# Memory tokens and sliding mask fetched ahead of the convolution's chunks, gate chunks first on VectorE, and four reorderings behind the sparse attention

### What is the reference?

```python
u = rms(x, norm_mix)
(dq, dckv, iq, ik, iw, sq, sk, sv, zz, xbc, dt, gates) = split(u @ w_in)
y_dsa = dsa_mixer(...) @ w_br_dsa      # indexer, top 256 keys of 1024, multi-query attention
y_swa = swa_mixer(sq, sk, sv) @ w_br_swa   # sliding window of two chunks of 64, with sinks
y_ssm = mamba2_mixer(zz, xbc, dt, ...) @ w_br_ssm   # causal conv of 4 taps, chunked scan, gated norm
merged = sum(sigmoid(g_i) * y_i)
x = x + merged @ w_out
x = x + cross_attention(rms(x, norm_xa), rms(mem, norm_mem))   # 256 memory tokens, 4 heads
x = x + swiglu(rms(x, norm_ffn))                               # 2816 hidden
```

### What was edited?

The memory tokens get a place of their own, `mtok` (it shares its space with `mL`, which is written later), and the sliding mask `swm` too. Both are fetched ahead of chunk 23 (`xbc1`); of the mask only the last 256 columns. The whole `bar` is fetched ahead of gate1. GpSimd then masks `swm` itself, and `bar` in a function of its own at gate0's place. VectorE does all chunks that `rest_past("gate2")` names before `sqs`, chunks 54 and 55 before the first `b_max`, and chunks 56 and 57 and the second memory gain after it. Behind the sparse attention: two `weigh` come before a chunk, two after it, and the off products last; `turn_keys` moves one chunk later; a semaphore `mv_first` marks the end of the first token tile's products of mem2 and mem3, and `xv`'s first half waits for that alone; one chunk less stands before the queries' gain.

```diff
@@ -187,7 +187,11 @@
         tri, after, cmask = sb("tri", [P, P]), sb("after", [P, P]), sb("cmask", [P, P])
         pcol, rowp, live = sb("pcol", [P, P]), sb("rowp", [P, 4 * HEADS]), sb("live", [P, NB])
         small = sb("small", [P, 320])
+        g = ExitStack()
+        mtok = sb("mtok", [P, MT, D], F32, g)
+        g.close()
         mL = sb("mL", [P, MT, KT, P], F32R)
+        swm = sb("swm", [P, 2 * P])
         counted, steps = sb("counted", [P, S]), sb("steps", [P, 30], I32)
         wraw = sb("wraw", [P, N_RAW, WORDS])
         wH, wL = sb("wH", [P, N_SPLIT, WORDS], F32R), sb("wL", [P, N_SPLIT, WORDS], F32R)
@@ -237,7 +241,7 @@
         pT, y_tok = sb("pT", [P, 2, S], F32, g), sb("y_tok", [P, D], F32, g)
         g1 = ExitStack()
         gates = sb("gates", [P, 3 * D], F32, g1)
-        s_tok, swm = sb("s_tok", [P, D], F32, g1), sb("swm", [P, 2 * P], F32, g1)
+        s_tok = sb("s_tok", [P, D], F32, g1)
         bar, scr = sb("bar", [P, S], F32, g1), sb("scr", [P, 512], F32, g1)
         skh, skl = sb("skh", [P, 2, 2 * P], F32R, g1), sb("skl", [P, 2, 2 * P], F32R, g1)
         g2 = ExitStack()
@@ -283,6 +287,7 @@
         ck_t, ck_cp, kv_pe, kv_rs, kv_out = (sem(x) for x in ("ck_t", "ck_cp", "kv_pe", "kv_rs", "kv_out"))
         ik, dt_s = sem("ik"), sem("dt_s")
         ix_pe, ix_relu, ix_acc = sem("ix_pe"), sem("ix_relu"), sem("ix_acc")
+        mv_first = sem("mv_first")
         tk_set, tk_sum, tk_mag, tk_val, masked, swm_s = (sem(x) for x in ("tk_set", "tk_sum", "tk_mag", "tk_val", "masked", "swm_s"))
         cv_first, cv_tap, cv_out, x_t, x_w, x_own, bt_cp, xs, xs_cp, bc_out = (
             sem(x) for x in ("cv_first", "cv_tap", "cv_out", "x_t", "x_w", "x_own", "bt_cp", "xs", "xs_cp", "bc_out"))
@@ -486,10 +491,11 @@
                 if c == tiles["sq1"][0] + 1:
 
                     done(sp, f"xbc{XBC_ORDER[-1]}")
-                    sp.dma_start(xv[:, 0, :], ap["mem"][0, 0:P, :]).then_inc(m_in, 16)
-                if c == tiles["sq1"][0] + 2:
-                    sp.dma_start(xv[:, 1, :], ap["mem"][0, P:2 * P, :]).then_inc(m_in, 16)
-                if c == tiles["sq1"][0] + 3:
+                if c == tiles[f"xbc{XBC_ORDER[5]}"][0]:
+                    for m in range(MT):
+                        sp.dma_start(mtok[:, m, :], ap["mem"][0, m * P:(m + 1) * P, :]).then_inc(m_in, 16)
+                    sp.dma_start(swm[:, :], ap["bar"][0, S - 2 * P:S].partition_broadcast(P)).then_inc(m_in, 16)
+                if c == tiles["gate1"][0]:
                     sp.dma_start(bar[:, :], ap["bar"][0].partition_broadcast(P)).then_inc(s_bar2, 16)
                 if c == tiles["mem1"][0]:
 
@@ -590,10 +596,8 @@
                 for half in range(2):
                     pool.tensor_tensor(by_head[:, :, :, half * HD:(half + 1) * HD], skr,
                                        wide(by(sm_(N_SK, 4), 2), [P, 2, 2, HD]), ALU.mult).then_inc(qk_sc, 1)
-                pool.wait_ge(s_bar2, 16)
-                pool.memset(bar[0:CHUNK, S - CHUNK:S], BARRED).then_inc(masked, 1)
-                pool.wait_ge(masked, 1)
-                pool.tensor_copy(swm[:, :], bar[:, S - 2 * P:S]).then_inc(swm_s, 1)
+                pool.wait_ge(m_in, 16 * (MT + 1))
+                pool.memset(swm[0:CHUNK, 2 * P - CHUNK:2 * P], BARRED).then_inc(swm_s, 1)
                 pool.wait_ge(swm_s, 1)
                 pool.memset(swm[:, 0:CHUNK], BARRED).then_inc(swm_s, 1)
                 pool.wait_ge(swm_s, 2)
@@ -604,6 +608,11 @@
                 pool.tensor_scalar(sm_(N_SQ, HEADS), sm_(N_SQ, HEADS), AT_SCALE, None, ALU.mult).then_inc(qk_sc, 1)
                 pool.tensor_scalar(sm_(N_Q, HEADS), sm_(N_Q, HEADS), AT_SCALE, None, ALU.mult).then_inc(qk_sc, 1)
 
+            def sparse_mask():
+
+                pool.wait_ge(s_bar2, 16)
+                pool.memset(bar[0:CHUNK, S - CHUNK:S], BARRED).then_inc(masked, 1)
+
             def memory_rest(m):
                 pool.wait_ge(m_hi, m + 1)
                 pool.tensor_tensor(flat(mL[:, m, :, :]), mem_g[:, m, :], flat(mH[:, m, :, :]).bitcast(F32), ALU.subtract)\
@@ -624,7 +633,7 @@
 
 
             besides = {tiles[f"xbc{XBC_ORDER[2]}"][0]: own_norms, tiles[f"xbc{XBC_ORDER[4]}"][0]: own_scaled, tiles[f"xbc{XBC_ORDER[4]}"][0] + 1: threshold,
-                       tiles["z0"][0]: sliding_mask, tiles["swa0"][0]: own_x, tiles["dsa0"][0]: own_skip, c_sparse + N_SPLIT + 2: lambda: memory_rest(0), c_sparse + N_SPLIT + 4: lambda: memory_rest(1)}
+                       tiles["z0"][0]: sliding_mask, tiles["gate0"][0]: sparse_mask, tiles["swa0"][0]: own_x, tiles["dsa0"][0]: own_skip, c_sparse + N_SPLIT + 2: lambda: memory_rest(0), c_sparse + N_SPLIT + 4: lambda: memory_rest(1)}
             for c in range(n_chunks):
                 if c in besides:
                     besides[c]()
@@ -876,15 +885,15 @@
             read_out(pe, "sq0", "sq1")
             pe.wait_ge(xs_cp, GROUPS)
             turn_row(banks(6), s_tok).then_inc(p_t, 1)
-            pe.wait_ge(m_in, 16 * MT)
+            pe.wait_ge(m_in, 16 * (MT + 1))
             pe.wait_ge(p_lo, 1)
-            turn_row(banks(4), xv[:, 0, :]).then_inc(m_tr, 1)
+            turn_row(banks(4), mtok[:, 0, :]).then_inc(m_tr, 1)
             pe.wait_ge(qk_sc, 2)
             pe.wait_ge(p_lo, 3)
             turn_row(ps[:, 2, :], scr, 4).then_inc(p_t, 1)
             gemm("gate3")
             pe.wait_ge(p_lo, 5)
-            turn_row(banks(6), xv[:, 1, :]).then_inc(m_tr, 1)
+            turn_row(banks(6), mtok[:, 1, :]).then_inc(m_tr, 1)
 
             def memory(i, dst, between):
 
@@ -901,6 +910,8 @@
                         mm(dst[m], mH[:, m, k, :], w, start=(k == 0), stop=False)
                         mm(dst[m], mH[:, m, k, :], wl, start=False, stop=False)
                         last = mm(dst[m], mL[:, m, k, :], w, start=False, stop=(k == KT - 1))
+                        if i >= 2 and m == 0 and k == KT - 1:
+                            last.then_inc(mv_first, 1)
                     last.then_inc(w_used, 1)
 
 
@@ -1106,7 +1117,7 @@
             def memory_values(i, between):
                 memory(i, (bank_of(f"mem{i}a"), bank_of(f"mem{i}b")), between)
 
-            memory_values(2, {1: turn_tokens, 2: turn_keys})
+            memory_values(2, {1: turn_tokens, 3: turn_keys})
             gemm("xq0", **from_set(5))
             gemm("xq1", **from_set(5))
             memory_values(3, {2: turn_queries, 3: cross_scores})
@@ -1471,9 +1482,9 @@
                     m = u // 2 - 1
                     act.wait_ge(b_s, PAIRS)
                     act.wait_ge(m_g, MT)
-                    act.wait_ge(m_in, 16 * MT)
+                    act.wait_ge(m_in, 16 * (MT + 1))
                     act.wait_ge(tk_val, 8)
-                    act.activation(counted[:, :], xv[:, m, :], ACT.Square, accum_out=sm_(MSS + m)).then_inc(m_ss, 1)
+                    act.activation(counted[:, :], mtok[:, m, :], ACT.Square, accum_out=sm_(MSS + m)).then_inc(m_ss, 1)
                     act.activation(flat(mH[:, m, :, :]), mem_g[:, m, :], ACT.Copy).then_inc(m_hi, 1)
 
             act.wait_ge(m_ss, MT)
@@ -1540,8 +1551,11 @@
             round_past("mem2", 3)
             rounded_set(5)
             round_past("mem2")
-            done(act, "mem2")
             for m in range(MT):
+                if m:
+                    done(act, "mem2")
+                else:
+                    act.wait_ge(mv_first, 1)
                 act.activation(xv[:, m, 0:512], bank_of(f"mem2{'ab'[m]}"), ACT.Copy, scale=sm_(MRS + m)).then_inc(free[m], 1)
 
             for i in range(2):
@@ -1826,7 +1840,7 @@
             rest_past("sq1", 1)
             sliding_squares()
             rest_past("sq1")
-            rest_past("gate2", 2)
+            rest_past("gate2")
             dve.wait_ge(p_hi, 3)
             other_half(banks(6), PAIRS, sqs, SQ, p_lo)
 
@@ -1835,12 +1849,8 @@
                 dve.tensor_tensor(by(mem_g[:, m, :], KT), by(banks((4, 6)[m]), KT), wide(pcol[:, MEM:MEM + KT], [P, KT, P]), ALU.mult)\
                     .then_inc(m_g, 1)
 
-            rest_past("gate2")
             key_rest(4, flat(skh[:, :, :]), flat(skl[:, :, :]), ps[:, 2, :], SK)
             memory_gain(0)
-            rest_past("gate3")
-            memory_gain(1)
-
 
             def b_max(u):
                 dve.wait_ge(b_s, u + 1)
@@ -1858,8 +1868,12 @@
 
             dve.wait_ge(swm_s, 3)
             dve.wait_ge(qk_sc, 5)
+            rest_past("gate3", 2)
             for u in range(PAIRS):
                 b_max(u)
+                if u == 0:
+                    rest_past("gate3")
+                    memory_gain(1)
                 rest_chunks(c_sliding + u + AHEAD)
 
             dve.wait_ge(tk_val, 8)
@@ -1975,12 +1989,14 @@
             rest_past("dsa0", 3)
 
             dve.wait_ge(d_st, 1)
+            weigh(0)
+            weigh(1)
+            rest_past("dsa0", 2)
+            weigh(2)
+            weigh(3)
             for g in range(GROUPS):
```

(10 more changed lines are left out.)

### Where does the old version spend its time?

One profiled execution on the slowest core, in us unless ns is written; L12 is line 12 of the kernel. 1 busy time (PEld: TensorE's weight loads), 2 busy tenths in 40 slices (PEclk: granted clock), 3 DMA queues, 4 the chain that ended last, 5 costly groups with the idle time before them and its releaser, 6 DMA issues.

```text
span 636.0 us, 8420 instructions; the slowest of 8 cores (628.2 to 636.0 us)
## 1 busy us (share of the span) xinstructions
PE 600.1 (94%) x3167; PEld 507.3 (80%) x3167; DVE 457.7 (72%) x531; ACT 414.3 (65%) x589; POOL 65.3 (10%) x168
## 2 busy tenths in 40 slices
PE   7989999999999999769989999999999989999996
PEld 6989987888888888559788888787867777788885
DVE  3785788543545597797757664799798848899994
ACT  5775565877756257848666554668565536988882
...
DMA  8844663211011039975222330467999846999970
GB/s 237 286 133 111 199 198 92 75 60 40 33 34 44 27 107 267 323 239 167 92 94 100 100 131 3 145 215 250 316 280 338 298 178 220 322 340 319 326 289 33
DMA packets 31704, 112.29 MB, mean 177 GB/s; under 512 B 3760, under 2 KB 4144, under 8 KB 31664
## 3 DMA queue, kind: packets, MB, share of 16 engines
...
...
## 4 chain that ended last, share of the span: by engine, by line
PE 72%; DVE 15%; DMA 5%; ACT 4%; issue 3%; SPq 0%; DVEq 0%; ACTq 0%
PE ps L647 22%; DVE wL L1615 7%; PE ps L672 6%; PE ps L826 6%; PE ps L827 6%; PE ps L828 6%; PE ps L987 4%; DMA wraw<-in_wstream 3%; PE ps L692 2%; PE ps L694 2%; PE ps L693 2%; PE ps L1157 2%; PE ps L1159 2%; PE ps L1158 2%; PE ps L850 1%
## 5 line engine op out<-in xcount | busy, mean ns | idle before, releaser
L1615 DVE TENSOR_TENSOR wL<-wraw,wH 128x1024 fp32r<-128x1024 f32 x145 | 177.5, 1255 | 16.2 <-ACT wH L1186 13.7
L1186 ACT ACTIVATE wH<-wraw 128x1024 fp32r<-128x1024 f32 x151 | 155.6, 1053 | 30.3 <-PE ps L647 13.4
L1781 DVE SCALAR_TENSOR_TENSOR acc<-ps,pcol,acc 128x1023 f32<-128x1023 f32 (+5 forms) x36 | 41.3, 1148 | 59.4 <-ACT acc L1288 58.6
L826 PE MATMUL ps<-uH,wH 128*128 128x512 f32 x160 | 64.2, 401 | 0.6 <-DVE sc L1730 0.6
L828 PE MATMUL ps<-uH,wL 128*128 128x512 f32 x160 | 63.3, 395 | 0.0
L827 PE MATMUL ps<-uL,wH 128*128 128x512 f32 x160 | 63.2, 395 | 0.0
L647 PE MATMUL ps<-wH,a0H 128*128 128x512 f32 x128 | 53.0, 414 | 8.6 <-DVE wL L1615 8.0
L647 PE MATMUL ps<-wH,a1H 128*128 128x512 f32 (+1 forms) x144 | 56.7, 394 | 2.2 <-ACT xv L1545 0.8
L1615 DVE TENSOR_TENSOR wL<-wffn,wH 128x1024 fp32r<-128x1024 f32 x45 | 52.8, 1221 | 5.5 <-ACT wH L1186 4.1
L647 PE MATMUL ps<-wH,a1L 128*128 128x512 f32 (+1 forms) x144 | 55.3, 384 | 0.0
L647 PE MATMUL ps<-wL,a1H 128*128 128x512 f32 (+1 forms) x144 | 55.3, 384 | 0.0
...
## 6 DMA issues: line engine op xcount, KB each, us to landing
...
```

Of the source, the lines that this page charges most:

```text
L826: mm(dst, w, uH[:, b0:b1, k, :], start=(k == 0), stop=False)
L1186: act.activation(hi, src, ACT.Copy).then_inc(w_hi, 1)
L1615: dve.tensor_tensor(lo, src, hi.bitcast(F32), ALU.subtract).then_inc(w_lo_d, 1)
L1781: dve.scalar_tensor_tensor(out=acc[:, t % 2, a + back:S], in0=conv_out(t)[:, 0:S - a - back], scalar=col(CW + tap * XC + j), in1=acc[:, t ...
```

### What were the times without the change?

| | |
|---|---|
| median of three runs | 638.39 us (637.16 to 639.01) |
| the profiled execution | 637.87 us |
| span of its slowest core | 636.0 us |
| spans of the eight cores | 628.2 to 636.0 us |
| TensorE, VectorE, ScalarE, GpSimd busy | 94%, 72%, 65%, 10% of the span |
| moved by DMA | 112.29 MB, 177 GB/s in the mean |

### Did it help?

Faster: a run takes 1.7% less time than it did.

The kernel after took 626.73 us in the median (638.39 before; 637.17 for the kernel before measured beside it). The ratio to the kernel before is 0.9825, 95% interval 0.9807 to 0.9843. The forecast was 625.7 us, range 620.5 to 631.0. On the 638.39 us from which the forecast started, the ratio makes 627.2 us: 11.2 us gained where 12.7 were forecast.

The account below looks back on a forecast made before the run. VectorE's list of work was taken to bound the stretch from 250.62 us to the sliding attention, by about 1 us. The sum 636.0 - 9.7 - 3.0 = 623.3 us of span gave a forecast of 625.7 us, range 620.5 to 631.0.

Parts of the forecast that it names:

- Stage, 9.7 us: sq1 to the sliding attention: with transfers moved and VectorE reordered, the second turn starts at 280.4 instead of 290.10 us.
- B: sq1 to gate3: transfers still pace this stretch, 2.6 us come back, 628.3 us; chance 0.13.
- F: Before the memory turn: a late landing of chunk 53 holds sqs, 2.68 us come back, 628.4 us; chance 0.08.
- E: Convolution: early transfers in front of xbc1 hold it beyond its 20 us of slack, 640 us; chance 0.03.
- the 1.5 us that the prediction set beside it: Stage: by the 358 GB/s rule TensorE would lose 0.09 us on each of 16 chunks; left out of the sum.
- Weighing, 0 us: Behind the sparse attention: weighing before the off products only moves TensorE's wait to dsa1's third chunk; bounds 0 to 0.4 us.
- Tail, 3.0 us: mem2 to the scores: three TensorE pauses go, 2.2 us, plus 0.8 for slow matmuls behind them; bounds 0 and 3.4.
- So all three go, 2.2 us: TensorE's pauses for the scaled keys (0.73), xv ahead of xq0 (0.78) and the queries' gain (0.68) all vanish.
- Rival C: Tail doesn't give its 3.0 us, as VectorE or a late xq or mem3 chunk becomes the wait: 628.7 us; chance 0.12.
- Clock, 0 us: Whole kernel: the forecast's sum holds no term for a change in TensorE's granted clock.
- rival D: From 320 us: the half-speed stretch, 3.4 us lost, may not come or may fall in slack: 622.3 us; chance 0.14.
- the 12.7 us of the sum: Whole span: 9.7 us up to the sliding attention's second turn and 3.0 us behind the sparse attention.

Follow-up runs that it names:

- fetch_only: Kernel before with only the transfers moved (memory tokens and sliding mask ahead of xbc1, large mask ahead of gate1): ratio 0.9942, 3.7 us under it.
- order_only: Kernel before with only VectorE's new order (gate3 chunks before sqs, first maximum before chunks 56, 57 and second gain): ratio 0.9927, 4.7 us gained.
- gain_first: Kernel after with the second memory gain and second maximum ahead of chunk 57 on VectorE: ratio 0.9837 to the kernel before.
- no_weigh: Kernel after with the off products in front of the weighing again: ratio 0.9819 to the kernel before.
- chunks_first: Kernel after with low parts ahead of the y, gate and merge operations in VectorE's list: ratio 0.9840 to the kernel before.
- round_first: Kernel after with ScalarE rounding chunks dsa0.3 and dsa1.0 before the last exponential of the decays: 624.47 us, ratio 0.9796 to the kernel before.
- tail_only: Kernel before with only the four reorderings behind the sparse attention: ratio 0.9990.
- early_late: Kernel after with the six early FFN chunks issued between the xo chunks instead of from mem2's third chunk on: ratio 0.9814 to the kernel before.

### Why the prediction held, and where it missed

**Stage, 9.7 us: 9.3 on the slowest core.** VectorE's list ended at 276.86 us for 276.8 forecast (it began 0.3 us earlier and took 26.6 us for 26.2), the second turn started at 280.47 for 280.4. `fetch_only` and `order_only` show that both parts are needed and add, and `gain_first` that the list was the bound behind `sqs`, by the 1.1 us that it gave at once. On the core that was slowest, TensorE's waits of over half a microsecond in the stage had summed to 10.2 us and are 2.8 on the slowest core now; the half-speed stretch that it had at 287 us, 1.7 us, and that no core has there after, makes up the rest of the 9.3. The other cores gained 5.4 to 8.8 us, as their stage had cost less before (47.0 to 50.4); the sum was made for the slowest core, and the median is that of the slowest core in each execution.

**Rivals B, F and E did not come.** TensorE waited 0.87 us for chunk 46 in the stage and for no other chunk as long. ScalarE waits in it once for a landing, 0.84 us for chunk 57 at 269.9 us, and VectorE comes to that chunk only at 274.5. The window from 255 us moved 249 GB/s. That is under the 358 GB/s that the Trainium skill gives for a core (HBM Reference, Specifications), and the 1.5 us that the prediction set beside it were not lost. No wait stands before the memory's turn. The chunk behind the early transfers (23) landed at 93.4 us and was rounded at 100.7.

**Weighing, 0 us: right**, and for the reason given (it cost 0.1 us). `no_weigh` gives the effect, `chunks_first` the reason (the wait moves with the order), `round_first` the converse (an earlier start shortens it).

**Tail, 3.0 us: missed, 1.3 us on the slowest core, and up to 3.3 on others.** The step that failed is "So all three go, 2.2 us" as the whole of the tail: the three pauses went, but with TensorE 3 us earlier at mem3 its chunks were only just landing, and up to 1.35 us came back as a pause ahead of the queries (1.88 in `tail_only`). Rival C named a late xq or mem3 landing; it came in part, on three of eight cores in the profile. What the step left unlooked at is the queue: six chunks of the feed-forward part are issued between mem2 and mem3, and `early_late` removed the pause by issuing them later. On the five cores without it the last stretch is 2.9 to 3.3 us shorter than the 162.8 before, 3.1 in the mean, so the 3.0 was the right size for the three pauses with the slow matmul behind each.

**Clock, 0 us: 1.6 us came, not by what rival D says.** The 3.4 us of the earlier trace rows left their place, and by the windows as much turned up at 300 and 408 us on the core that is now slowest. By the marks a cost of 3.9 us became one of 2.3 (1.6 and 0.7), since the stretch at 409 us cost less than half of what it took at 300: up to the square of y, where VectorE's list is the bound, it cost nothing, and behind it a wait of 0.4 to 0.5 us for y's low part at 420 to 424 us, which the four cores without the stretch have, was not there. D had priced the whole as a gain; a stretch that moves gives little. Against the 12.7 us of the sum 12.4 us of span came: 0.4 less in the stage, 1.7 less in the tail, 1.5 more in the middle (the clock's 1.6 less 0.1) and 0.3 at the start.

The predicted time was 1.0 us below the median. That the total is nearer than its terms is luck, as the tail's miss and the clock's gift nearly cancel.
